# The second branch's gates of the third block, formed beside the last state-space group

## The edit

The eight gate products of the second branch leave the loop over output tiles. Six run interleaved with the last group, two behind its group-norm sums. Their sigmoids are kept in eight tiles (`GATE3`) that the groups before have done with. High halves of the first fourteen result tiles wait for the last group's gating only; ScalarE and VectorE form some halves before, and some behind, their steps of the last norm. The halves move to tiles 54 to 69, the halves of the merged result into the gate tiles.

```diff
@@ -274,6 +274,7 @@
         self.GD = list(range(20, 28)) + list(range(36, 40)) + list(range(16, 20))
         self.Y = [32, 33, 34, 35, 56, 69, 57, 58]
         self.GATE = [24, 25, 26, 27, 67, 68, 70, 71]
+        self.GATE3 = [48, 49, 50, 51, 52, 53, 70, 71]
         self.gcols = m.small[:, 224:288].rearrange("p (q b h) -> p q b h", q=4, h=HEADS)
         self.gcol_bg = m.small[:, 288:304].rearrange("p (b h) -> p b h", h=HEADS)
 
@@ -937,16 +938,17 @@
                           U, um)
         last_norm = iter(())
         for g in range(MG):
-            following = self.pe_ssd_inputs(e, g + 1, U, um) if g + 1 < MG else iter(())
+            following = self.pe_ssd_inputs(e, g + 1, U, um) if g + 1 < MG else self.pe_late_gates(e, range(6), U, um)
             pump(self.pe_ssd_group(e, g, last_norm), following, 1.1)
             drain(following)
             last_norm = self.pe_group_norm(e, g)
-        drain(last_norm)
+        next(last_norm)
+        drain(self.pe_late_gates(e, range(6, KD), U, um))
         for f in range(KD):
-            self.pe_gated(e, f, 1, "w_proj_b_3", lambda k: (r(48 + k), r(32 + k)), lambda k: VE.at("yb3_low", k),
-                          range(2 * KD), U, um)
+            drain(self.pe_product(e, "lin", ("p3", 1, f), "w_proj_b_3", f, lambda k: (r(54 + k), r(32 + k)),
+                                  lambda k: VE.at("yb3_low", k), range(2 * KD)))
         after = self.pe_residual_sums(e, "out3", "var", None, True)
-        for f, _ in enumerate(self.pe_linear(e, "out3", "w_out_3", range(8), lambda k: (r(64 + k), r(24 + k)),
+        for f, _ in enumerate(self.pe_linear(e, "out3", "w_out_3", range(8), lambda k: (r(self.GATE3[k]), r(24 + k)),
                                              lambda k: VE.at("merged_low", k))):
             after(f)
         drain(self.pe_feed_forward(e, "mlp", [("up", "w_mlp_up_3", 0)], 32, "w_mlp_down_3",
@@ -996,6 +998,12 @@
     def pe_ssd_inputs(self, e, g, U, um):
         for j, (f, _, _) in enumerate(self.ssd_tiles(g)):
             yield from self.pe_product(e, "lin", ("ssd", g, j), "w_in_3", f, U, um)
+            yield
+
+    def pe_late_gates(self, e, fs, U, um):
+
+        for f in fs:
+            yield from self.pe_product(e, "lin", ("g3", 1, f), "w_in_3", 72 + f, U, um)
             yield
 
     def pe_gated(self, e, f, branch, proj, src, ready, kts, U, um):
@@ -1624,19 +1632,27 @@
             self.act_gated(e, f, 0, VE.at("gated", 0, f - 1) if f else VE.at("ya3_low", KD - 1))
         last_norm = iter(())
         for g in range(MG):
-            following = self.act_ssd_inputs(e, g + 1) if g + 1 < MG else iter(())
+            following = self.act_ssd_inputs(e, g + 1) if g + 1 < MG else self.act_late_gates(e, range(6))
             pump(self.act_ssd_group(e, g, last_norm), following, 1.1)
             drain(following)
             last_norm = self.act_group_norm(e, g)
-        drain(last_norm)
-        for k in range(2 * KD):
-            e.wait_ge(*VE.at("yb3", k))
+        def high(k):
+            e.wait_ge(*VE.at("yb3" if k >= 2 * KD - 2 else "ssd_gated", 2 * KD - 1))
             e.wait_ge(*PE.at("ssd_y", MH - 1))
-            AC.after(e).activation(r(48 + k), t(32 + k), ACT.Copy).then_inc(AC.sem, AC.mark("yb3_high", k))
+            AC.after(e).activation(r(54 + k), t(32 + k), ACT.Copy).then_inc(AC.sem, AC.mark("yb3_high", k))
+        next(last_norm)
+        for k in range(6):
+            high(k)
+        next(last_norm)
+        for k in range(6, 10):
+            high(k)
+        drain(self.act_late_gates(e, range(6, KD)))
+        for k in range(10, 2 * KD):
+            high(k)
         for f in range(KD):
-            self.act_gated(e, f, 1, VE.at("gated", 1, f - 1) if f else VE.at("yb3_low", 0))
+            self.act_highs(e, "p3", 1, f)
             e.wait_ge(*VE.at("merged", f))
-            AC.after(e).activation(r(64 + f), t(24 + f), ACT.Copy).then_inc(AC.sem, AC.mark("merged_high", f))
+            AC.after(e).activation(r(self.GATE3[f]), t(24 + f), ACT.Copy).then_inc(AC.sem, AC.mark("merged_high", f))
         for f in range(KD):
             self.act_highs(e, "out3", f)
             self.act_square(e, "out3", "var", f, t(f), VE.at("out3", "res", f))
@@ -1690,6 +1706,26 @@
                 e.wait_ge(*VE.at("ssd_conv", g, j))
                 AC.after(e).activation(dst, dst, ACT.Silu).then_inc(AC.sem, AC.mark("ssd_in", g, j))
             yield
+
+    def act_late_gates(self, e, fs):
+        PE, AC, VE = self.PE, self.AC, self.VE
+
+        def out(f):
+            e.wait_ge(*PE.at("g3", 1, f))
+            if f < 6:
+                e.wait_ge(*VE.at("ssd_done", MG - 2))
+            else:
+                e.wait_ge(*PE.at("ssd_y", MH - 1))
+            AC.after(e).activation(self.t(self.GATE3[f]), self.bank("g3", 1, f), ACT.Sigmoid,
+                                   bias=self.v("b_gates_3", 8 + f)).then_inc(
+                AC.sem, AC.mark("g3", 1, f, frees=("g3", 1, f)))
+        for f in fs:
+            self.act_highs(e, "g3", 1, f)
+            yield
+            if f > fs[0]:
+                out(f - 1)
+            yield
+        out(fs[-1])
 
     def act_gated(self, e, f, branch, ready):
         AC = self.AC
@@ -2454,20 +2490,29 @@
             self.dve_gated(e, f, 0, t(24 + f))
         last_norm = iter(())
         for g in range(MG):
-            following = self.dve_ssd_inputs(e, g + 1) if g + 1 < MG else iter(())
+            following = self.dve_ssd_inputs(e, g + 1) if g + 1 < MG else self.dve_late_gates(e, range(6))
             pump(self.dve_ssd_group(e, g, last_norm), following, 1.1)
             VE.here("ssd_done", g)
             drain(following)
             last_norm = self.dve_group_norm(e, g)
+        def low(k):
+            self.dve_low(e, 32 + k, 54 + k, t(32 + k), AC.at("yb3_high", k), "yb3_low", k)
+        next(last_norm)
+        drain(self.dve_late_gates(e, range(6, KD)))
+        for k in range(6):
+            low(k)
         drain(last_norm)
-        for k in range(2 * KD):
-            self.dve_low(e, 32 + k, 48 + k, t(32 + k), AC.at("yb3_high", k), "yb3_low", k)
+        for k in range(6, 2 * KD):
+            low(k)
         for f in range(KD):
-            self.lows(e, VE, "g3", 1, f)
             self.lows(e, VE, "p3", 1, f)
-            self.dve_gated(e, f, 1, S[4])
-            VE.after(e).tensor_tensor(t(24 + f), t(24 + f), S[4], ALU.add).then_inc(VE.sem, VE.mark("merged", f))
-            self.dve_low(e, 24 + f, 64 + f, t(24 + f), AC.at("merged_high", f), "merged_low", f)
+            gate = t(self.GATE3[f])
+            e.wait_ge(*AC.at("g3", 1, f))
+            e.wait_ge(*PE.at("p3", 1, f))
+            VE.after(e).tensor_tensor(gate, gate, self.bank("p3", 1, f), ALU.mult).then_inc(
+                VE.sem, VE.mark(frees=("p3", 1, f)))
+            VE.after(e).tensor_tensor(t(24 + f), t(24 + f), gate, ALU.add).then_inc(VE.sem, VE.mark("merged", f))
+            self.dve_low(e, 24 + f, self.GATE3[f], t(24 + f), AC.at("merged_high", f), "merged_low", f)
         add = self.dve_add_to_x(e, "out3")
         for f in range(KD):
             self.lows(e, VE, "out3", f)
@@ -2539,6 +2584,12 @@
                     e.wait_ge(*self.PE.at("ssd_y", 4 * (g - 2) + 3))
                 drain(self.dve_taps(e, dst, self.S[ch % 2], lambda i, ch=ch: self.v("conv_w_3", i * 32 + ch),
                                     self.v("conv_b_3", ch), 4, "ssd_conv", g, j))
+            yield
+
+    def dve_late_gates(self, e, fs):
+        for f in fs:
+            self.lows(e, self.VE, "g3", 1, f)
+            yield
             yield
 
     def dve_gated(self, e, f, branch, out):
```

## The computation

```python
def third_block(x, ...):
    h = rms_norm(x, norm_mix_g)
    proj = h @ w_in
    uv, z, xbc, dt_raw, gate_logits = jnp.split(proj, _SPLITS, axis=-1)
    y_a = gmlp_spatial_gating(uv, ...)
    y_b = mamba2_branch(z, xbc, dt_raw, ...)      # 2048 wide, 8 groups of 256
    gates = jax.nn.sigmoid(gate_logits + b_gates)
    gate_a, gate_b = jnp.split(gates, 2, axis=-1)
    merged = gate_a * (y_a @ w_proj_a) + gate_b * (y_b @ w_proj_b)
    x = x + merged @ w_out
    ...

def mamba2_branch(z, xbc, ...):
    xbc = silu(causal_depthwise_conv_3(xbc, conv_w, conv_b))
    ...
    y = ssd_chunked(xh, dt, a, bm, cm) + d_skip[:, None] * xh
    yg = (y * silu(z)).reshape(bsz, seqlen, 8, 256)
    yn = yg * rsqrt(mean(yg * yg, axis=-1) + eps)
    return yn.reshape(bsz, seqlen, 2048) * ssm_norm_g
```

## The kernel as it stood

| | before |
|---|---|
| median of 3 runs | 4047.24 us (4044.26 to 4048.85) |
| the profiled execution's own time | 4050.57 us |
| its span in the profile | 4048.8 us |
| TensorE (PE) busy | 3635.1 us, 90% |
| VectorE (DVE) busy | 2113.8 us, 52% |
| ScalarE (ACT) busy | 1450.6 us, 36% |
| the chain that ended last, by engine | PE 68%, DVE 22%, ACT 8%, issue 1% |

### Its profile

One profiled execution on the slowest core, in us unless ns is written; L12 is line 12 of the kernel. 1 busy time (PEld: TensorE's weight loads), 2 busy tenths in 40 slices (PEclk: granted clock), 3 DMA queues, 4 the chain that ended last, 5 costly groups with the idle time before them and its releaser, 6 DMA issues.

```text
span 4048.8 us, 40053 instructions
## 1 busy us (share of the span) xinstructions
PE 3635.1 (90%) x15628; PEld 2807.3 (69%) x15628; DVE 2113.8 (52%) x2792; ACT 1450.6 (36%) x1806; POOL 293.2 (7%) x152
## 2 busy tenths in 40 slices
PE   7999688888999886799999899979998888898998
PEld 5887566576888565566776588856776665686886
DVE  7555699754333436566432433344457777534443
ACT  2322326433222444366222232234334554323222
POOL 3000000000000143222222000000000000000000
PEclk9999899899999887799999999989999998998999
DMA  7563122222332110111111232322221111222322
GB/s 291 182 195 122 52 65 71 78 73 69 98 99 90 52 63 32 37 63 45 47 55 50 76 99 95 97 65 68 79 78 51 48 52 42 68 93 68 96 97 73
DMA packets 94109, 331.52 MB, mean 82 GB/s; under 512 B 10448, under 2 KB 11600, under 8 KB 93664
## 3 DMA queue, kind: packets, MB, share of 16 engines
q1 hardware_dynamic: 92336, 325.68, 24.6%
q10 hardware_dynamic: 1584, 3.28, 0.2%
HBM read 326.82 MB, written 2.10 MB: 81 GB/s over the span
## 4 chain that ended last, share of the span: by engine, by line
PE 68%; DVE 22%; ACT 8%; issue 1%; DMA 0%; POOL 0%; DVEq 0%; SPq 0%; ACTq 0%; POOLq 0%
PE bank L372 17%; PE bank L373 16%; PE bank L374 16%; DVE work L1961 7%; PE bank L417 3%; PE bank L441 2%; PE bank L442 2%; DVE weight_ring_low L1767 2%; PE bank L443 2%; PE bank L376 2%; PE bank L820 2%; DVE scratch L1865 2%; DVE work L2568 1%; ACT weight_ring_high L1100 1%; ACT L1713 1%
## 5 line engine op out<-in xcount | busy, mean ns | idle before, releaser
L372 PE MATMUL bank<-work_split,weight_ring_high 128*128 128x512 f32 x3664 | 1496.5, 408 | 107.1 <-DVE weight_ring_low L1767 92.3
L373 PE MATMUL bank<-work_split,weight_ring_high 128*128 128x512 f32 x3664 | 1446.3, 395 | 0.0
L374 PE MATMUL bank<-work_split,weight_ring_low 128*128 128x512 f32 x3664 | 1444.6, 394 | 0.0
L372 PEld LDWEIGHTS bank<-work_split,weight_ring_high 128*128 128x128 f32 x3664 | 700.6, 191 | 325.8 <-issue 95.1
L1767 DVE TENSOR_TENSOR weight_ring_low<-weight_ring,weight_ring_high 128x1024 fp32r<-128x1024 f32 (+1 forms) x452 | 547.5, 1211 | 562.0 <-ACT weight_ring_high L1100 549.6
L373 PEld LDWEIGHTS bank<-work_split,weight_ring_high 128*128 128x128 f32 x3664 | 701.7, 192 | 151.8 <-issue 14.2
L374 PEld LDWEIGHTS bank<-work_split,weight_ring_low 128*128 128x128 f32 x3664 | 699.5, 191 | 150.8
L1100 ACT ACTIVATE weight_ring_high<-weight_ring 128x1024 fp32r<-128x1024 f32 (+1 forms) x528 | 554.7, 1051 | 685.5 <-PE bank L374 475.0
L1767 POOL TENSOR_TENSOR weight_ring_low<-weight_ring,weight_ring_high 128x1024 fp32r<-128x1024 f32 x76 | 189.5, 2493 | 853.4 <-ACT weight_ring_high L1100 445.0
L441 PE MATMUL bank<-work_split,weight_ring_high 128*128 128x512 f32 x448 | 182.3, 407 | 64.0 <-DVE work_split L1854 44.4
L1961 DVE SCALAR_TENSOR_TENSOR work<-work,vector_columns 128x511 f32<-128x511 f32 (+7 forms) x258 | 192.2, 745 | 9.1
(11 more groups left out here) (347 smaller groups left out, 3288.8 us busy)
## 6 DMA issues: line engine op xcount, KB each, us to landing
weight_ring<-weights SPq DMA_DIRECT2D x504, 512.0 KB, 3.3
work<-ada_w_T SPq DMA_DIRECT2D x72, 512.0 KB, 4.3
weight_ring<-weights SPq DMA_DIRECT2D x24, 384.0 KB, 3.0
weight_ring<-weights SPq DMA_DIRECT2D x24, 256.0 KB, 2.6
work<-x SPq DMA_DIRECT2D x4, 512.0 KB, 11.5
work<-rel_rows ACTq DMA_DIRECT2D x8, 256.0 KB, 3.1
out<-work SPq DMA_DIRECT2D x1, 2048.0 KB, 6.2
constant_columns<-constants SPq DMA_DIRECT2D x1, 1408.0 KB, 9.1
```

The source lines that it names most:

```text
L372: e.matmul(bank, pair(w[0], at), x, start=first, stop=False)
L373: e.matmul(bank, pair(w[0], at), x_low, start=False, stop=False)
L374: last = e.matmul(bank, pair(w[1], at), x, start=False, stop=end)
```

## Measured

The edit saved 0.53% of the run time.

| | before | changed |
|---|---|---|
| median | 4047.15 us | 4025.66 us |
| lowest to highest, 4 runs each | 4044.26 to 4048.85 | 4024.38 to 4026.58 |
| the profiled execution's own time | 4050.57 us | 4024.38 us |
| its span | 4048.8 us | 4022.6 us |
| ratio | | 0.9947 (95% interval 0.993 to 0.9965) |

The changed kernel is 21.5 us faster, 0.53%. The two profiled spans lie 26.2 us apart, but 3.5 us of that come ahead of the last group, in code that is the same in both (the group's first matmul starts at 3412.66 us instead of 3416.16); the change can't account for them. The comparison that follows therefore counts from that matmul.

A forecast was written before the change was run, and what follows sets the result against it. TensorE was taken to bound this part, waiting for VectorE where it waits. 39.5 us (seven gates) - 18 (group) - 0.5 (tail) = 21 us saved, so 4026 us, 4018 to 4035 for 8 in 10.

The forecast's parts named there:

- seven gates: Stretch after the last group and tail: seven gate products leave it, saving 39.5 us, none hidden behind another engine.
- The group's growth: Last group with six gate products beside it: grows from 37.5 us to 55.5 us, 18 more.
- The tail: From the last group's end to the second branch's first product's end: about 34 us, as now; 0.5 us allowed.
- The mechanism: Behind the group: halves precede root and 3.4 us reciprocal, so the last ten low halves start about 25 us after it.
- the 6.7 us wait of before: Tail before the change: TensorE stands 6.73 us while VectorE forms sixteen low halves (12.63 us) before the next weights'.
- The way to the other side: Group 25.5 us more, tail 8, lower clock behind it 7.5: 41 us against 39.5, 4049 us; slower given 0.02.

## Review

### Why the prediction was right

The forecast was 4026 us, 21 us less than before; measured were 4025.66 us, 21.5 less. Below, "the group" is the last of the eight state-space groups, and "the tail" the stretch from its end to the end of the first projection of the second branch. A gate is a product of 24 matmuls.

**Main cause, shown.** The last group left TensorE idle 13.3 of 37.4 us, waiting mostly for VectorE's states, and at a granted clock of 0.73. Six gate products beside it are 32.7 us of TensorE's work (144 matmuls, 0.227 us from start to start), and they lengthen the group by 13.2 us: 19.5 us of them cost nothing. With only these six gates kept from the change the kernel took 4025.33 us, the changed kernel 4025.66, the one before 4047.24. Most of that gain is the group's; that kernel also forms the first projection's weights earlier, and its tail, with one gate of 5.4 us fewer in it, is 7.4 us shorter than before (23.4 instead of 30.8), which leaves 2 us for the tail. The place of the gates was tested by itself as well: in a kernel with the norm's steps ahead of all halves, moving the six gates from beside the group to behind it raised the time by 16.4 us (4018.15 to 4034.54 us). The halves were interleaved with the gates' weights there in another order, but TensorE waited for none of them.

**That seven gates (six now beside the group, one more in the tail) leave the stretch behind the tail at their full price** was right: nothing waits there, the granted clock is 1.00 in both kernels, and it shortened by 38.1 us, seven times 24 matmuls. The forecast had 39.5, since it took 0.235 us a matmul from the busy time of a stretch that ran in part at the lower clock (granted clock 0.96); without that, matmuls start 0.227 us apart.

**The group's growth was over-estimated**, 18 us against 13.2. The forecast took the 55.5 busy us of the group ahead of the last as TensorE's work for a group with six products. That group has a granted clock of 0.92, so part of those 55.5 us is time at half clock. The last group's own matmuls are busy for 24.1 us in the kernel before and, once the gates stand between them, for 50.7 - 32.7 = 18.0 us. By this sum, which takes 0.227 us for each of the gates' matmuls, the 19.5 us are 13.3 of waits and about 6 of clock.

The two levels are plain in the changed kernel's tail: behind a wait of 4.72 us the matmuls of 512 columns start 0.43 us apart (the lower level, 1.2 GHz), further on 0.23 us (2.4 GHz). The Trainium skill, "TensorE: Matmul & The Clock Gate", section "Part 1: The HAM clock gate", says that TensorE runs at the lower level after it has been idle and at the upper one when it has been busy; this trace agrees, with 0.43 us behind the 4.72 us wait and 0.23 us once it has been busy again.

**The tail was mis-sized at both ends.** The forecast read the end of the first projection of the kernel before at 3486.26 us, 33.2 us behind the group, and expected 34 after the change. That row already belongs to the next gate: the projection's 24 last matmuls begin at 3476.96 and end at 3484.4, 30.8 us behind the group. The changed tail takes 34.6 us, close to the forecast's 34, so its growth was 3.8 us and not 0.5. The mechanism was the one named: halves of tiles and of weights stand ahead of the root and the reciprocal, and the ten last low halves start 24.1 us behind the group (forecast 25). With the norm's steps put first on both engines, TensorE's waits of 1.3 and 4.7 us for halves and the half clock behind the longer one went, the tail took 25.7 us, and the kernel 4018.15 us, 7.5 us less than the changed one.

So the mechanism was right, but that the sum met the measurement within 0.5 us was luck, through errors that cancelled: the group grew 4.8 us less than forecast, the tail 3.3 us more, and the seven gates were 1.4 us cheaper.

**What the forecast did not see** is that the part beside the norm is worth nothing as built. Two gates (10.9 us) are hidden there, but with them left in the loop and all halves behind the norm the time is the same (4025.33 us). They do pay once the norm's steps come first: 4018.15 us, 7.2 us less than with these two in the loop. It also did not see that the 6.7 us wait of before was only an order: with the weights' halves formed ahead of the sixteen tile halves, the kernel before took 4041.14 us, 6.1 us less, with no gate moved. The changed kernel carries this order in it without an edit to that end.

**The way to the other side** (a group of 63 us, a tail 8 us longer, a lower clock behind it) did not come: the group took 50.7 us, the tail 3.8 us more, and the 177 us behind the tail have a granted clock of 0.96, as the same work has in the kernel before.

**Open:** why moving the six gates behind the group cost 16.4 us by the medians and 18.1 us by the two profiled stretches; the start of the last group alone varied from 3411.17 to 3416.16 us among the kernels, in code that none of them changes. Which part of the reordering with the norm's steps first gave its 7.5 us was not separated, and putting more than six gates beside the group was not tried.

### What to carry to other kernels

Independent products put between the dependent ones of a serial stage can cost far less than their own time, here 13.2 us for 32.7 us of work, as they fill its waits and keep the clock up. Before giving products to the stage behind it, look at the order of what feeds that stage. Here it paid to put first what has the longest chain behind it (root, reciprocal, scaling, last halves), and work that is merely ready early after it: 7.5 us. When a stretch's busy time is carried to another stretch, take its granted clock along.

### What the runs showed of the hardware

A group with the same matmuls was busy 24.1 us with gaps between them (granted clock 0.73) and, worked out as 50.7 us less the gates' 32.7, 18.0 us without (1.00): the 13.3 us of waits, the longest 5.7 us, went with about 6 us more of busy time. The changed kernel shows it in small, in the chain of work behind its 4.72 us wait; the columns are start, duration, engine and line:

```profile
3488.17 0.80 PE bank L373
3488.96 0.43 PE bank L374
3489.39 0.43 PE bank L375
...
3494.08 0.38 PE bank L374
3494.46 0.23 PE bank L375
```

Its 1.27 us wait ahead of that left the pace at 0.23 us. On ScalarE, each change between Exp and Sigmoid beside the group costs a table load of 1.28 us, seven more than in the kernel before, and none of it reached TensorE, which has no wait left in that group.
